# Two more weight places, a reordered cross attention and a merged last norm in a two-layer decoder trunk

### What does this kernel compute?

```python
def reference(x, mem, ...):              # x 256 x 1024, mem 256 x 1024, float32, two layers
    h = x
    for l in range(DEPTH):
        xn = rmsnorm(h, norm_mix[l])
        ...                              # sparse attention, short convolution, gated recurrence
        h = h + jnp.dot(jnp.concatenate([o_nsa, o_conv, o_hgrn], axis=-1), w_out[l])
        h = h + cross_attention(rmsnorm(h, norm_cross[l]), rmsnorm(mem, norm_mem[l]),
                                cross_wq[l], cross_wkv[l], cross_wo[l])
        h = h + hier_moe(rmsnorm(h, norm_ffn[l]), ...)   # 32 experts, two per token,
                                         # gate and up 1024 x 1024, down 512 x 1024 each
    return rmsnorm(h, norm_final)
```

### Which lines change?

The kernel is built with a 1 KiB DMA scratch, and a new buffer `spare` of 16 KiB per partition is the odd pairs' own place for load 3 in both layers; the place in `streams` now serves load 4 of the last layer. First loads are issued at other points. In cross attention ScalarE does the first exponentials before the copies of the memory values, takes one eviction (`xo0`) from VectorE and gives it half of another (`zT3`, now `zT3` and `zT4`). The last norm computes both inverse roots in one go and shares the scaling between VectorE and ScalarE. Some events share a semaphore.

```diff
-LEADS = [[3] * 4 + [2] * 4 + [1] * 4, [4] * 3 + [3] * 3 + [2] * 3 + [1] * 3]
+LEADS = [4] * 3 + [3] * 3 + [2] * 3 + [1] * 3
...
+        spare = sb("spare", [P, 4096])
...
         def odd_slot(s):
-            return dense[:, s, :] if s < 3 else eslot(s)
+            return dense[:, s, :] if s < 3 else spare[:, :] if s == 3 else eslot(s)
...
         def last_odd_slot(s):
-            return streams[:, :, :].rearrange("p s c -> p (s c)") if s == 3 else odd_slot(s)
+            return streams[:, :, :].rearrange("p s c -> p (s c)") if s == 4 else odd_slot(s)
...
         def odd_apart(l, s):
-            return s < 3 or l == DEPTH - 1 and s == 3
+            return s < 4 or l == DEPTH - 1 and s == 4
...
-                for u in range(3, 12):
+                for u in range(3, 9):
                     load_unit(u)
+                load_of(3, 3, True)
+                for u in range(9, 12):
+                    load_unit(u)
+                wait_drained(sp, l, "av")
+                bank_full(sp, l, "o7")
+                alone(sp)
+                for s in (1, 3, 4, 5):
+                    load_of(s % 2, s)
                 bank_full(sp, l, "wo3")
                 alone(sp)
-                for s in range(1, 6):
-                    load_of(s % 2, s)
+                load_of(0, 2)
+                load_of(2, 0, True)
+                load_of(3, 1, True)
                 bank_full(sp, l, "memv")
                 alone(sp)
                 load_of(0, 0)
-
-                load_of(2, 0, True)
-                load_of(3, 1, True)
                 bank_full(sp, l, LAST_USE[11])
                 alone(sp)
                 load_of(2, 2, True)
-                ahead = int(odd_apart(l, 3))
+                ahead = int(odd_apart(l, 4))
                 if ahead:
                     sp.wait_ge(ev("memG_ring"), l)
                     bank_full(sp, l, "rt")
                     alone(sp)
-                    load_of(3, 3, True)
+                    load_of(2, 4, True)
...
                     sp.wait_ge(efilled[2], it)
                     alone(sp)
-                    load_expert((t + ahead) % PAIRS, 3, odd != (ahead == 1))
+                    load_expert((t + 1) % PAIRS, 3, not odd)
+
+                def large_down(t, odd, it):
+
+                    sp.wait_ge(efilled[5], it * 2 - 1)
+                    alone(sp)
+                    load_expert((t + ahead) % PAIRS, 4, odd != (ahead == 1))
...
                 turned("y", G_CROSS, 1)
+                exps(NN)
                 bk = bank_full(act, l, "memv")
                 for tt in range(2):
                     ins = copy(memv[:, tt, :], bk[:, tt * 256:(tt + 1) * 256], mem_rs[:, tt:tt + 1])
                 bank_drained(ins, "memv")
-                exps(NN)
...
+                bank_drained(drain("xo0", [(coT[:, :, 0:P], lambda b: two(b[:, 0:256]), 1.0)]), "xo0")
...
-                turned("z", G_FFN, 1)
+                turned("z", G_FFN, 1, 2)
...
-                act.activation(xhat[:, tt, :], h[:, tt, :], ACT.Square,
+                act.activation(dense[:, tt, 0:D], h[:, tt, :], ACT.Square,
                                accum_out=ssq[:, tt:tt + 1]).then_inc(ev(f"squares{tt}_final"), 1)
+            act.wait_ge(ev("root_final"), 1)
+            act.activation(xhat[:, 1, :], xhat[:, 1, :], ACT.Identity,
+                           scale=rs[:, 1:2]).then_inc(ev("out1_ready"), 1)
...
             dve.wait_ge(s_gain, 16)
+            V.tensor_tensor(xhat[:, 1, :], h[:, 1, :], gain_row, MUL)
             for tt in range(2):
                 dve.wait_ge(ev(f"squares{tt}_final"), 1)
-                setup.link(inverse_root(setup.link, rs[:, tt:tt + 1], ssq[:, tt:tt + 1], 1.0 / D))
-                V.scalar_tensor_tensor(xhat[:, tt, :], h[:, tt, :], rs[:, tt:tt + 1], gain_row, MUL,
-                                       MUL).then_inc(ev("out_ready"), 1)
+            inverse_root(setup.link, rs, ssq, 1.0 / D).then_inc(ev("root_final"), 1)
+            dve.wait_ge(ev("root_final"), 1)
+            V.scalar_tensor_tensor(xhat[:, 0, :], h[:, 0, :], rs[:, 0:1], gain_row, MUL,
+                                   MUL).then_inc(ev("out0_ready"), 1)
...
-    nc = _bacc.Bacc("TRN2", target_bir_lowering=False, num_devices=1)
+    nc = _bacc.Bacc("TRN2", target_bir_lowering=False, num_devices=1, dynamic_dma_scratch_size=1024)
```

More of the change, by code:

```diff
@@ L49 @@
     2: ["xT3", "rsrow", "cmph", "vwgl", "cmp_s_0"] + [f"s{n}_0" for n in range(NN)] + ["hs", "wo2"]
-       + [f"s{n}_0" for n in range(NN, NG)],
+       + [f"s{n}_0" for n in range(NN, NG)] + ["zT4"],
     3: ["xT0", "hf", "ksvs", "cmpo", "cmp_s_1"] + [f"s{n}_1" for n in range(NN)] + ["wo1"]
@@ L71 @@
 LEVELS_K = [f"kt{n}" for n in HALVES[1:] + [128]]
+STAGES = {f"{what}{tt}": [f"{what}{tt}_{stage}" for stage in stages] for what, stages in (
+    ("h", ("cross", "ffn")), ("squares", ("cross", "ffn")), ("rstd", ("cross", "ffn")),
+    ("xhat", ("mix", "cross", "ffn"))) for tt in range(2)}
+ORDERS = {"qt": LEVELS_Q, "kt": LEVELS_K} | STAGES
+ORDER_OF = {name: of for of, names in ORDERS.items() for name in names}
 STEPS_AHEAD = 12
-LEADS = [[3] * 4 + [2] * 4 + [1] * 4, [4] * 3 + [3] * 3 + [2] * 3 + [1] * 3]
+LEADS = [4] * 3 + [3] * 3 + [2] * 3 + [1] * 3
 def flat(ap):
@@ L270, in hymba @@
         eloaded_of = [[sem(f"expert{s}_loaded_{l}") for s in range(6)] for l in range(DEPTH)]
-        odd_loaded_of = [[sem(f"odd_expert{s}_loaded_{l}") for s in range(3 + l)] for l in range(DEPTH)]
+        odd_loaded_of = [[sem(f"odd_expert{s}_loaded_{l}") for s in range(4 + int(l == DEPTH - 1))]
+                         for l in range(DEPTH)]
         vloaded = sem("memory_value_weights_loaded")
@@ L277, in ev @@
         def ev(name):
-            of = name[0:2] if name in LEVELS_Q or name in LEVELS_K else name
+            of = ORDER_OF[name] if name in ORDER_OF else name
             if of not in events:
@@ L283, in nth @@
         def nth(name, l):
-            for order in (LEVELS_Q, LEVELS_K):
-                if name in order:
-                    return l * len(order) + order.index(name) + 1
+            if name in ORDER_OF:
+                order = ORDERS[ORDER_OF[name]]
+                return l * len(order) + order.index(name) + 1
             return l + 1
@@ L458, in down @@
                     load_expert(t % PAIRS, 5, odd)
-                    sp.wait_ge(efilled[5], it * 2 - 1)
-                    alone(sp)
-                    load_expert(t % PAIRS, 4, odd)
+                    if not ahead:
+                        large_down(t, odd, it)
                 def turn(t, odd, it, lead):
                     if lead == 0:
-                        if not ahead:
-                            other_rows(t, odd, it)
                         down(t, odd, it)
@@ L470, in turn @@
                     if lead == 1:
-                        if not ahead:
-                            other_rows(t, odd, it)
                         down(t, odd, it)
                     large_rows(t, odd, it)
-                    if lead >= 2 and not ahead:
-                        other_rows(t, odd, it)
                     if lead == 2:
@@ L481, in turn @@
                         down(t, odd, it)
-                    if ahead:
-                        other_rows(t, odd, it)
+                    other_rows(t, odd, it)
                     if lead == 4:
                         down(t, odd, it)
+                    if ahead:
+                        large_down(t, odd, it)
                 for t in range(1, 1 + STEPS_AHEAD):
-                    turn(t, t % 2 == 1, t, LEADS[l][t - 1])
+                    turn(t, t % 2 == 1, t, LEADS[t - 1])
                 odd_reg = sp.alloc_register(f"sp_odd_pair_{l}")
@@ L497, in _ @@
                 it = sp.snap(odd_reg, min_val=1, max_val=MAXP * PAIRS)
-                if not ahead:
-                    other_rows(PAIRS - 1, True, it)
                 down(PAIRS - 1, True, it)
@@ L507, in _ @@
             for tt in range(2):
-                sp.wait_ge(ev("out_ready"), tt + 1)
+                sp.wait_ge(ev(f"out{tt}_ready"), 1)
                 alone(sp)
@@ L959, in turn_half @@
                     settled(f"co{2 + j}")
[L960 to L964, removed]
+                    for use, d0, d1 in (("zT2", 0, 4),) if j == 0 else (("zT3", 0, 2), ("zT4", 2, 4)):
+                        bk = bank_free(pe, l, use)
+                        for d in range(d0, d1):
+                            k = 4 * j + d
+                            ins = pe.transpose(bk[:, (d - d0) * P:(d - d0 + 1) * P], h[:, 1, k * P:(k + 1) * P], ident)
+                        bank_done(ins, use)
                 bk = bank_free(pe, l, "rt")
                 def route(tt, j):
-                    settled(f"zT{2 * tt + j}")
+                    settled(f"zT{2 * tt + j}", *(["zT4"] if tt == j == 1 else []))
                     for k in range(4 * j, 4 * j + 4):
@@ L1133, in norm, with turned @@
                         scale(stage)
-                def turned(prefix, gain, tt):
```

(8 more changed lines are left out.)

### What does the profiler show before the change?

The page is one execution under the profiler, slowest core; times in us unless marked ns, Lnnn a source line. Parts: engine busy times, 40 slices in busy tenths (PEclk is TensorE's granted clock), DMA queues, the critical chain, the costliest instruction groups (busy, mean ns, idle before and its releaser), DMA issues.

```text
span 1355.6 us, 26062 instructions
## 1 busy us (share of the span) xinstructions
PE 1214.8 (90%) x10680; PEld 720.0 (53%) x10680; DVE 482.4 (36%) x1096; ACT 244.9 (18%) x569; POOL 77.5 (6%) x104
## 2 busy tenths in 40 slices
PE   7999997998898898899899999979999899898995
PEld 6878664444444344344488885644444444343442
DVE  4276436322322232222243663352322232222323
ACT  3013223111111111111120222321111111111111
POOL 0221300100000000000031130000000000000000
PEclk9999997999999999999999999979999999899998
DMA  8331357999999999999944113889999999999993
GB/s 363 110 146 63 125 242 316 401 427 429 428 428 429 427 430 428 428 429 427 417 168 158 35 63 125 356 348 430 426 428 430 427 429 428 428 429 427 429 429 147
DMA packets 33268, 455.28 MB, mean 336 GB/s; under 512 B 3776, under 2 KB 4160, under 8 KB 5312
## 3 DMA queue, kind: packets, MB, share of 16 engines
q1 hardware_dynamic: 33216, 454.59, 80.0%
HBM read 453.53 MB, written 1.05 MB: 335 GB/s over the span
## 4 chain that ended last, share of the span: by engine, by line
PE 63%; DMA 28%; DVE 4%; issue 2%; ACT 2%; SPq 1%; DVEq 0%; ACTq 0%
PE bank L517 61%; DMA share<-in_w_dn 27%; DVE rest L1890 1%; PE bank L747 1%; PE bank L576 1%; ACT rest L1296 1%; SPq L393 1%; DMA share<-in_mem 1%; PE bank L1053 0%; DVE h L1510 0%; ACT streams L1209 0%; ACT rest L1209 0%; PE bank L525 0%; DVE share L1584 0%; PE bank L1045 0%
## 5 line engine op out<-in xcount | busy, mean ns | idle before, releaser
L517 PE MATMUL bank<-share,rest 128*32 128x512 f32 (+1 forms) x2432 | 274.7, 533 | 52.2 <-DMA share<-in_w_dn 38.2
L517 PE MATMUL bank<-dense,rest 128*32 128x256 f32 (+2 forms) x1824 | 187.2, 474 | 8.9 <-DMA share<-in_w_gu 5.9
L517 PEld LDWEIGHTS bank<-share,rest 128*32 128x32 f32 x2432 | 99.7, 114 | 152.5 <-issue 119.4
L517 PE MATMUL bank<-ring,rest 128*32 128x256 f32 (+1 forms) x1792 | 175.5, 479 | 2.8 <-DVE rest L1841 1.8
L517 PE MATMUL bank<-streams,dense 128*128 128x256 f32 (+2 forms) x992 | 166.2, 341 | 1.8 <-ACT streams L1140 1.8
L517 PEld LDWEIGHTS bank<-streams,dense 128*128 128x128 f32 (+1 forms) x992 | 144.3, 177 | 19.1 <-issue 3.5
L517 PE MATMUL bank<-rest 96*128 96x512 f32 (+1 forms) x288 | 122.0, 579 | 34.2 <-DVE rest L1890 34.2
L517 PEld LDWEIGHTS bank<-rest,xhat 128*128 128x128 f32 x1056 | 126.1, 196 | 42.7 <-issue 42.7
L517 PE MATMUL bank<-rest,xhat 128*128 128x96 f32 x1056 | 137.0, 284 | 2.6 <-DVE rest L1799 2.6
L517 PEld LDWEIGHTS bank<-dense,rest 128*32 128x32 f32 (+1 forms) x1824 | 68.2, 111 | 115.9 <-issue 85.6
L517 PEld LDWEIGHTS bank<-ring,rest 128*32 128x32 f32 x1792 | 62.8, 111 | 105.0 <-issue 82.1
(11 more groups left out here) (241 smaller groups left out, 970.8 us busy)
## 6 DMA issues: line engine op xcount, KB each, us to landing
share<-in_w_dn SPq DMA_DIRECT2D x64, 2048.0 KB, 18.6
ring<-in_w_gu SPq DMA_DIRECT2D x48, 2048.0 KB, 20.6
dense<-in_w_gu SPq DMA_DIRECT2D x48, 2048.0 KB, 23.8
share<-in_w_gu SPq DMA_DIRECT2D x24, 2048.0 KB, 21.5
dense<-in_w_units SPq DMA_DIRECT2D x18, 2048.0 KB, 9.4
streams<-in_w_gu SPq DMA_DIRECT2D x8, 2048.0 KB, 27.0
dense<-in_w_units SPq DMA_DIRECT2D x4, 1024.0 KB, 6.0
dense<-in_w_units SPq DMA_DIRECT2D x2, 1184.0 KB, 5.6
```

What stands on the lines that cost most here:

```text
L517: return pe.matmul(out_ap, lhsT=lhsT, rhs=rhs, start=start, stop=stop, skip_group_check=True)
```

### How fast was the old version?

| what | value |
|---|---|
| time, median of three | 1358.72 us (1358.48 to 1359.0) |
| profiled execution | 1357.6 us, span 1355.6 us |
| granted TensorE clock, mean | 0.971 |
| busy: PE, PEld, DVE, ACT | 90%, 53%, 36%, 18% of the span |
| HBM read | 453.53 MB, 335 GB/s over the span |
| chain that ended last | PE 63%, DMA 28%, DVE 4%, issue 2%, ACT 2% |
| PE waiting for DMA into `share`, down weights | 38.2 us, 17 times |
| one weight load | 2048 KB |

### Faster or slower?

New time over old: 0.9898, so faster.

The changed kernel takes 1345.03 us (median of four, 1343.95 to 1346.34) against 1358.86 us (median of four) for the kernel before: ratio 0.9898, 95% interval 0.9881 to 0.9915, or 13.8 us less. The profiled execution took 1346.34 us, with a span of 1344.3 us and a mean granted clock of 0.972; its span is 11.3 us shorter than that of the profile before. The profiled execution of the changed kernel is the slowest of its four, and that of the kernel before (1357.6 us) is faster than any of the four in its median, so the two profiles show less of the gain than the medians do.

A forecast was written before the change was run, and what follows sets the result against it. The prediction took the expert loops to be bound by weight traffic, with DMA engines fully busy at 428 GB/s. Its terms summed as 1358.7 - 9.8 - 2.6 - 1.7 = 1344.6 us, range 1340 to 1351.

The forecast's parts named there:

- One load of 4.90 us less per layer, 9.8 us in all: Expert loops: one more place per layer takes one 4.90 us load out of the saturated stretch, 9.8 us in all.
- The extra loads land where the DMA engines stand idle and delay nothing: Ahead of the expert loops: the new place's load can land in idle DMA time, such as 159 to 183 us.
- TensorE leaves room: Expert loops: sixteen pairs at 26.2 us need 419 us, against loops of about 450 and 441 us.
- Cross attention 1.3 us per layer: Cross attention: value copies moved behind the exponentials and the last eviction split save 1.3 us per layer, 2.6 us in all.
- The last norm 1.7 us: Kernel end: merged, shared roots and scalings save 2.97 us less about 1.2 us for waiting and bunched stores: 1.7 us.
- The way to the other side: Projections: earlier expert loads delay their weights, holding TensorE some 9 us per layer, ending near 1363 us; slower: chance 0.04.

### Why was the prediction right?

The forecast was 1344.6 us (range 1340 to 1351); the kernel took 1345.03 us, 13.8 us less than before. The main cause is the two further weight places. The expert loops are bound by weight loads at 428 GB/s, and a load that is already there, or queued, when the loop starts is one that the saturated stretch need not make. With the two places alone the kernel was 10.2 us faster.

That the total came out within 0.4 us is in part luck. The forecast took off 9.8, 2.6 and 1.7 us; measured one by one, the places brought 10.2 us, cross attention 2.1 us and the last norm 0.1 us, 12.4 us in all. The two smaller terms were 2.1 us too large, and the about 1.4 us that the whole gained beyond its parts is within the scatter of the runs.

1. *One load of 4.90 us less per layer, 9.8 us in all.* Right. The two places alone gave a ratio of 0.9923 (0.9907 to 0.9938), and everything but the places and the earlier loads made the kernel 1.7 us faster (0.9989, 0.998 to 0.9998). TensorE's waits for expert weights fell by 10.0 us. Over eight profiles the further load took 3.9 us from layer 0's loop and 6.3 us from layer 1's, 10.2 us together, so the forecast's 4.9 us each holds for the sum and not for each layer. Taking only layer 1's new place away made the kernel 6.6 to 7.4 us slower than the change's two timings; the trace puts 6.1 us of that in that layer's loop (441.2 us instead of 435.1 us), 1.7 us of it products at half clock. In layer 0 the place came together with a new order of the loop's loads, and no run parts the two.

2. *The extra loads land where the DMA engines stand idle and delay nothing.* Right in its effect, and looser than needed. The forecast leant on idle stretches shortly before the loop, such as 159 to 183 us; layer 0's further load is issued earlier, at 82.67 us, and lands by about 91 us, in a stretch that was in part idle before. With all first loads issued as late as before, the engines never paused ahead of the second loop, and the kernel took 1345.73 us against 1345.85 us for the change beside it. So of two parts of the diff that look like one idea, more places and earlier loads, the first carried the gain and the second none.

3. *TensorE leaves room.* Right: both loops stay above the 419 us that sixteen pairs of 26.2 us need (441 and 435 us in the profile). The forecast put layer 0's loop at about 450 us; the chain has 444.0 us (231.76 to 675.74), which leaves less room but enough. What the two loops gain is not what one layer's profile shows alone, though: layer 0's became 2.8 us shorter (444.0 to 441.2 us) and layer 1's 5.9 us (440.9 to 435.1 us), where the start of the last pair's down products, counted from the loop's start, moved by 4.5 and 4.2 us. Those products took 5.37 us where the granted clock was 1.00 and 7.06 us where some 3 us of them ran at 0.50, and the two layers had changed sides between the profiles of before and after. The second profile of the changed kernel has the same sides as the first. The Trainium skill, in "TensorE: Matmul & The Clock Gate", section "What's actually happening", says that the clock has two levels and that the point of change varies between runs of one kernel. The trace agrees with the levels, 0.50 and 1.00; as to the variation, 64 such products in the middle of layer 1's loop took 5.37 us in one profile of the changed kernel, at 1072.18 us, and 7.06 us in the other, at 1073.08 us, after waits for weights of 2.30 and 2.91 us.

4. *Cross attention 1.3 us per layer.* Right in kind, a little large. From the first addition after the projections to the first pair of the loop, layer 0 went from 49.33 us (182.43 to 231.76) to 48.36 us (182.00 to 230.36) and layer 1 from 49.31 us to 48.20 us: 1.0 and 1.1 us. The value copies and the first exponentials did leave the chain, but TensorE's products that ran beside them (56 in 8.29 us) took their place in it.

5. *The last norm 1.7 us.* This is the term that failed. The forecast took the second root and scaling off (2.97 us) and put back about 1.2 us for waiting and bunched stores; what had to be put back measured 2.85 us. The merged norm alone gave a ratio of 0.9997 (0.9988 to 1.0006) and a tail 0.13 us shorter. The scalings end 1.45 us sooner and not 2.97 us, and the two-stage order had hidden the first store under the second scaling; with both stores issued at the end the time from the last scaling to the end grew from 3.15 to 4.48 us, by 1.33 us.

6. *The way to the other side,* that the earlier loads hold up the projection weights by some 9 us per layer, did not happen: the first additions after the projections come at 182.0 us instead of 182.4 us in layer 0 and 847.0 us instead of 851.3 us in layer 1, as far ahead as layer 0 had already brought them.

The buffer came together with the smaller DMA scratch; no run has the buffer with the scratch left as it was. With the scratch at 1 KiB and the old places, both loops still ran at 428 GB/s. The Trainium skill, in "SBUF — State Buffer", section "SBUF size: 192, 224, or 256?", describes that scratch as 16 KiB per partition for the descriptor rings of the software path; the trace agrees in so far as the loads stand under a queue of kind hardware_dynamic, with 454.59 MB before and after.

### What carries over to other kernels?

In a loop bound by weight traffic, count the loads that the saturated stretch must still make; each one that finds a place before the loop starts is worth about its transfer time, 4.9 us here (10.2 us measured for two), while TensorE has room; how far that goes no run shows. Issuing the same loads earlier is worth nothing where every place is full, or its load queued, by the time the loop frees its first. Before merging stages at the end of a kernel, look at what the first stage's store was hidden under: here 1.45 us of arithmetic was paid for with 1.33 us of stores that nothing hid any more.

### What did the runs show of the hardware?

After a wait for weights of 1.6 to 1.9 us TensorE could go on at full clock or fall to half of it: after 1.92 us (layer 0 before) the 64 down products took 5.37 us at a granted clock of 1.00, after 1.61 us (layer 0 after) 7.06 us. The clock was still 1.00 in that wait and fell to 0.50 within about 1 us after the products had begun again, for some 3 us: a step of 1.7 us, over a third of what one place is worth.

The first 160 products of a loop took between 15.96 and 17.01 us. Even so, loops with the same number of loads ahead were within 0.9 us of each other where that number was ten or eleven, and within 2.3 us where it was nine, so lengths from several profiles price one load where a single pair of profiles misleads: 2.8 and 5.9 us by one pair, 3.9 and 6.3 us by all eight.
